# Idle gaps of TensorE filled with products nobody reads, a score step moved, eight small products folded away, and logits issued in pairs

## The chip, the cores and the metric

The kernel runs on the 8 cores of one Trainium2 chip. Every core runs the same program on its own window of the sequence: it gets all weights, and 512 tokens of which the last 64 are its own. No core sends anything to another. The metric is the device time of the slowest core in microseconds (us), the median over several executions; less is better.

## The reference

One decoder layer over 512 tokens of width 1024, in float32. Cut to what matters here:

```python
m = silu(c) @ w + b                                 # adaLN: shift, scale, gate, from one row c
h = rmsnorm(x) * (1 + scale) + shift
proj = h @ w_in                                     # -> q, k, v, index q/k/weights, s5 input, GLA parts, gates
# A: sparse attention. score(q, s) = sum over 8 index heads of w_h * relu(qi_h . ki_s)
score = einsum('bqh,bqhs->bqs', wb, relu(dots))     # causal; the top 128 keys of each query
p = softmax(q.k / 8 over the chosen keys); y_a = p @ v    # 8 heads of 64
# B: S5 state space layer (tables of powers, scan), gelu, GLU
# C: gated linear attention in chunks of 64, whose gate comes from a rank-16 projection
y = sum_i sigmoid(gate_i) * (y_i @ w_branch_i); x = x + gate * rmsnorm(y @ w_out)
h = rmsnorm(x) * (1 + scale) + shift                # a second adaLN
x = x + gate * rmsnorm((gelu(conv(h @ w_up)[0]) * conv(h @ w_up)[1]) @ w_down)
```

## The kernel before

Instructions and semaphore waits of each engine are written out by hand, so the order in the code is the order on the engine. The weights lie in HBM as "panels" of 1 MB (128 x 2048 float32). SyncE loads 36 early and 62 late panels, each into one of 16 places when that place's last reader is done; `panels` is the tensor, and `ring`, `r`, `h_hi`, `h_lo` and `highs` are the regions they land in.

TensorE's PSUM has 8 banks: four are "acc" banks used in turn (`acc(n)`, use n waits until use n-4 was copied), three are "side" banks (`side(n)`, use n waits until use n-3 was copied), and one is "slow". `then_inc` and `wait_ge` are the signals; `SIDE` and `ACC` number the uses.

The order of the stages on TensorE:

1. The eight token transposes per quarter of x, then the adaLN row `silu(c) @ w`: `gemv_panel` (L1518, `bank<-ring,cpad`), four 32-column products per panel. ScalarE copies the row to `gemv`, and `gemv_columns` (`bank<-ones,gemv`) turns it into columns, from which VectorE makes `mod` and scales h (L1118 to L1131).
2. `u_block`, the S5 input product. Each float32 weight is split in a high and a low part (`highs_r`, and `r_r` or `ring_r`), likewise h (`h_hi_r`, `h_lo_r`), and three fp32r products of 128x512 replace one of float32.
3. The index query (`SIDE["iq"]`), then `SIDE["lrik"]`: index key (three copies, 96 rows) and rank-16 features (16 rows) of all tokens, then `SIDE["iw"]`: the 8 index weights of the own tokens. S5 tables on VectorE run beside (`w1_table`, `w2_table`, then the powers `ph` in doubling steps m = 1 to 32).
4. The slabs k, v, q and more. `dots(h)` (`bank<-gemv_r,r_kv_r`) stands between pieces of the k slab. ScalarE takes its relu (`dots_relu`, L778), and VectorE adds it to `work` (`score`, L1189). relu h waits for score h-2, since two buffers are there; `dots(h)` waits for relu h-3. Between, TensorE makes rows of a second adaLN (`rows_of`, `folded`), whose bank "slow" ScalarE copies in the same queue as the relus.
5. Attention: for each of 8 heads a logits product (L1518, `bank<-r_kv,r_ph 64*128 64x512`; head h lies in partitions 0 to 63 or 64 to 127), VectorE's mask and maximum (L1401), ScalarE's exp (L888), four transposes (L1980), a copy, and the product with v (`values`). Other products (`gl0a` and so on: the gates; `gatt`, `kv`, `o`: the gated linear attention) stand in between.
6. Branches, output product, two norms (`sums` adds squares over partitions, `bank<-stat,mb`), then six `up` blocks and the `down` product.

## Time and profile before

| | us |
|---|---|
| runs (3): median; lowest; highest | 418.58; 417.73; 433.1 |
| the profiled execution: its own time; span of its slowest core (core 5) | 419.83; 418.1 |
| spans of the eight cores | 413.5 to 418.1 |
| core 5 busy: TensorE products; VectorE; ScalarE; GpSimd | 387.1; 216.3; 156.9; 64.2 |
| share of the chain that ended last: PE; DVE; DMA | 73%; 13%; 7% |
| mean granted TensorE clock, core 5 | 0.971 |

PE is TensorE, PEld its weight loads, DVE VectorE, ACT ScalarE, POOL GpSimd, SP SyncE. Busy time says that an engine had work under way; a wait ends with the engine or transfer named as its releaser. The clock is a share of 2.4 GHz. One float32 product stands as two records, one of fp32r or a transpose as one.

### The profile page before, as it was taken

Reading aid. Unit: us, or ns where it says so; the run is one execution under the profiler, and the core shown is the slowest. Engines: PE = TensorE matmul, PEld = TensorE weight load, DVE = VectorE, ACT = ScalarE, POOL = GpSimd, SP = SyncE. Lnnn points to the kernel's source line nnn. Section 1 sums busy time; section 2 is a strip of 40 time slices with the busy share of each in tenths; the row PEclk is TensorE's granted clock in tenths of the full one; section 3 lists DMA queues with packets and bytes.
Section 4 is the critical chain, followed back from the end, with each engine's and each line's share of the span. In section 5 each row is a group of like instructions: output and inputs, shape, how many; then the busy total and the mean of one; then the engine's idle time right before and its main releaser. Section 6 shows DMA issues by size and latency. Waiting matters only on the chain.

```text
span 418.1 us, 6758 instructions; the slowest of 8 cores (413.5 to 418.1 us)
## 1 busy us (share of the span) xinstructions
PE 387.1 (93%) x2693; PEld 215.7 (52%) x2693; DVE 216.3 (52%) x568; ACT 156.9 (38%) x293; POOL 64.2 (15%) x94
## 2 busy tenths in 40 slices
PE   0768999999799999999999999999996999999994
PEld 0535676777477665876633444555333333444531
DVE  1679399999998999963103210132313302334631
ACT  3833154542321114372246335553123204433730
POOL 1000325104006014748200000001400000000000
PEclk9966999999899999999999999999998799999999
DMA  7999996208846979363979999999999999999941
GB/s 195 308 345 325 332 324 223 103 0 169 234 121 215 279 259 288 135 230 113 294 212 319 333 342 334 348 302 319 330 328 335 324 314 344 332 332 347 311 168 25
DMA packets 21599, 109.66 MB, mean 262 GB/s; under 512 B 2336, under 2 KB 2480, under 8 KB 13888
## 3 DMA queue, kind: packets, MB, share of 16 engines
q1 hardware_dynamic: 19168, 103.03, 75.7%
q0 software_dynamic: 2256, 6.05, 6.0%
q8 instruction: 21, 0.34, 0.3%
q10 hardware_dynamic: 144, 0.15, 0.2%
q14 instruction: 10, 0.08, 0.1%
HBM read 106.47 MB, written 1.57 MB: 258 GB/s over the span
## 4 chain that ended last, share of the span: by engine, by line
PE 73%; DVE 13%; DMA 7%; issue 2%; ACT 2%; POOL 1%; SPq 1%; DVEq 0%; ACTq 0%
PE bank L1518 69%; DMA ring<-panels 7%; POOL ring_r L509 1%; PE bank L2070 1%; PE bank L1980 1%; PE bank L1646 1%; DVE r_tmp L1158 1%; DVE r L1163 1%; DVE r_tmp L1009 1%; DVE r_tmp L1008 1%; ACT r_tmp L913 1%; DVE r_tmp L1010 1%; DVE r_tmp L1011 1%; DVE r_tmp L1161 1%; DVE r L1164 1%
## 5 line engine op out<-in xcount | busy, mean ns | idle before, releaser
L1518 PE MATMUL bank<-h_hi_r,highs_r 128*128 128x512 f32 x80 | 34.0, 425 | 2.6 <-ACT h_hi_r L663 2.1
L1493 DVE SCALAR_TENSOR_TENSOR r_tmp<-r_u,cols_sb,r_tmp 128x64 f32<-128x64 f32 x88 | 20.9, 282 | 28.7 <-ACT r_tmp L976 27.2
L1518 PE MATMUL bank<-h_lo_r,highs_r 128*128 128x512 f32 x80 | 32.4, 406 | 0.1
L1518 PE MATMUL bank<-r,r_kv 128*32 128x256 f32 (+2 forms) x256 | 31.1, 449 | 0.6 <-ACT r_kv L663 0.6
L1518 PE MATMUL bank<-ring,r_s 128*32 128x256 f32 (+2 forms) x192 | 30.7, 472 | 0.0
L1518 PE MATMUL bank<-highs_r,h_hi_r 128*128 128x512 f32 (+1 forms) x72 | 28.4, 395 | 0.0
L663 ACT ACTIVATE r_ph<-bank 128x512 f32<-128x512 f32 (+2 forms) x21 | 10.8, 520 | 44.3 <-PE bank L1518 30.2
L1518 PE MATMUL bank<-highs_r,h_lo_r 128*128 128x512 f32 (+1 forms) x72 | 27.3, 379 | 0.0
L1518 PE MATMUL bank<-ring_r,h_hi_r 128*128 128x512 f32 (+1 forms) x72 | 27.2, 378 | 0.0
L1518 PE MATMUL bank<-ring,cpad 128*32 128x512 f32 x152 | 21.8, 652 | 5.8 <-DMA ring<-panels 3.4
L1518 PE MATMUL bank<-h_hi_r,ring_r 128*128 128x512 f32 x64 | 25.4, 396 | 0.2 <-DVE ring_r L1141 0.2
L509 POOL TENSOR_TENSOR ring_r<-ring,highs_r 128x512 fp32r<-128x512 f32 x16 | 21.2, 1354 | 23.2 <-ACT highs_r L663 23.2
L1518 PE MATMUL bank<-r_kv,r_ph 128*128 128x64 f32 (+2 forms) x96 | 23.7, 385 | 0.0
L663 ACT ACTIVATE highs_r<-ring 128x2048 fp32r<-128x2048 f32 (+1 forms) x12 | 17.7, 1479 | 15.8 <-DMA ring<-panels 15.8
L1401 DVE CUSTOM_DVE_ANT_0 r_tmp<-bank,mb 128x512 f32<-128x512 f32 x8 | 5.5, 691 | 33.4 <-PE bank L1518 33.4
L1518 PEld LDWEIGHTS bank<-r,r_kv 128*32 128x32 f32 (+2 forms) x256 | 13.2, 123 | 17.4 <-issue 13.6
L1518 PEld LDWEIGHTS bank<-h_hi_r,highs_r 128*128 128x128 f32 x80 | 15.8, 197 | 12.3 <-issue 8.0
L1518 PEld LDWEIGHTS bank<-ring,r_s 128*32 128x32 f32 (+2 forms) x192 | 11.5, 127 | 18.7 <-issue 16.8
L663 ACT ACTIVATE gemv<-bank 128x512 f32<-128x512 f32 x12 | 7.2, 597 | 37.0 <-PE bank L1518 30.9
L1518 PE MATMUL bank<-ring,r_kv 128*32 128x256 f32 (+1 forms) x168 | 20.9, 468 | 0.0
L663 ACT ACTIVATE r_kv<-bank 128x512 f32<-128x512 f32 (+1 forms) x16 | 9.2, 582 | 28.6 <-PE bank L1518 28.1
L1518 PEld LDWEIGHTS bank<-h_lo_r,highs_r 128*128 128x128 f32 x80 | 15.7, 196 | 4.2 <-DVE h_lo_r L1144 0.7
(356 smaller groups left out, 714.1 us busy)
## 6 DMA issues: line engine op xcount, KB each, us to landing
ring<-panels SPq DMA_DIRECT2D x48, 1024.0 KB, 13.6
r<-panels SPq DMA_DIRECT2D x24, 1024.0 KB, 23.0
h_hi<-panels SPq DMA_DIRECT2D x8, 1024.0 KB, 23.2
h_lo<-panels SPq DMA_DIRECT2D x8, 1024.0 KB, 22.0
highs<-panels SPq DMA_DIRECT2D x8, 1024.0 KB, 23.0
r<-x SPq DMA_DIRECT2D x4, 512.0 KB, 8.9
u_dram<-r_u POOLq DMA_DIRECT2D x1, 1024.0 KB, 5.6
r_u<-u_dram POOLq DMA_DIRECT2D x8, 128.0 KB, 9.5
```

Source lines behind the costliest of these rows:

```text
L509: eng.tensor_tensor(low_at(p)[:, cut], panel_at(p)[:, cut], high_at(p)[:, cut].bitcast(F32), ALU.subtract).then_inc(signal, 1)
L663: act.activation(dst, src, ACT.Copy, scale=scale).then_inc(signal, 1)
L913: act.activation((junk, junk_h)[i], src, ACT.Square, accum_out=stat[:, first + i:first + i + 1]).then_inc(y_sq, 1)
L1008: st.do(tt_(t[0], ar, br, ALU.mult))
L1009: st.do(tt_(t[1], ai, bi, ALU.mult))
L1010: st.do(tt_(t[2], ar, bi, ALU.mult))
L1011: st.do(tt_(t[3], ai, br, ALU.mult))
L1158: st.do(tt_(t[0], cT[:, 0], ar, ALU.mult))
L1161: st.do(tt_(t[3], cT[:, 1], ar, ALU.mult))
L1401: dve.tensor_tensor_reduce(logit[:, i % 2], side(n)[:, :], mb, -(DH ** -0.5), 3.0e38, ALU.add, ALU.min, amax[:, i:i + 1]).then_inc(side_ou ...
L1493: stt(cb[:, j % 2, r, q], uT[:, j % 2, r, q, 2 - back:2 - back + OWN], col("conv_w", (2 - back) * 2 * NF + ch), cb[:, j % 2, r, q], ALU.mu ...
L1518: ins = pe.matmul(dst, w, moving, start=start, stop=stop, **kw)
```

## The change

Four edits.

- `in_between` issues float32 products of the 128x128 identity with itself, whose result nobody reads: 3 before the last token transposes, 3, 9, 2, 2 and 8 around the first adaLN panels, 7 and 4 around the second norm's sum. Each group stands ahead of a wait of TensorE; the first three products also stand behind the wait for the scaled fourth quarter of x.
- The 8 index weights' columns join the key/rank product (120 columns instead of 112), for all tokens; their own 8 products go, and a transpose of 24 rows, behind the ScalarE copy (`ik_top`), brings them into the token layout.
- `score(2)` runs before the doubling step m = 16 instead of before m = 32.
- Logits of heads 2i and 2i+1 are issued one behind the other, and the probabilities of an odd head are transposed before the next pair. `s_use` and `pt_use` give the uses of the side banks in the new order.

```diff
--- before.py
+++ after.py
@@ -168,11 +168,11 @@
 
 def s_use(h):
 
-    return SIDE["att"] + max(2 * h - 1, 0)
+    return SIDE["att"] + 4 * (h // 2) + h % 2
 
 
 def pt_use(h):
-    return SIDE["att"] + min(2 * h + 2, 2 * HA - 1)
+    return SIDE["att"] + 4 * (h // 2) + 2 + h % 2
 
 
 class Steps:
@@ -296,7 +296,7 @@
 
 
         iq_tok = [v[:, 0:4 * RIK].rearrange("p (h r d) -> p h r d", h=4, r=3) for v in (qtok, work)]
-        ik3, lr = gemv_r[0:RIK, BW:2 * BW], grow[RIK:RIK + RANK, :]
+        ik3, lr, lr_iw = gemv_r[0:RIK, BW:2 * BW], grow[RIK:RIK + RANK, :], grow[RIK:RIK + RANK + HI, :]
         relu = tiles(r_kv[:, 2048:3072], 2)
         iqT = kv_r[0:RIK, 3072:4096].rearrange("p (h t) -> p h t", h=HI)
         k_sb, v_sb = tiles(r_kv[:, 0:2048], NB), tiles(r_kv[:, 2048:4096], NT)
@@ -756,8 +756,8 @@
             n = SIDE["lrik"]
             side_read(act, n)
             copy(ik3, side(n)[0:RIK, :], ik_top)
-            copy(lr, side(n)[RIK:RIK + RANK, :], ik_top)
-            side_copy(SIDE["iw"], iw[:, :], side(SIDE["iw"])[:, 0:HI], (HI * DI) ** -0.5)
+            copy(lr_iw, side(n)[RIK:RIK + RANK + HI, :], ik_top)
+            side_copy(SIDE["iw"], iw[:, :], side(SIDE["iw"])[:, RANK:RANK + HI], (HI * DI) ** -0.5)
             act.wait_ge(h_split, NK)
             act.wait_ge(h_kept, 1)
             for i in range(2):
@@ -1212,8 +1212,10 @@
                 src = (pc, ps)
             st.do(dve.tensor_copy(rho, mag.unsqueeze(2).broadcast_to([P, GP, NM])))
             for m in (1, 2, 4, 8, 16, 32):
-                if m == 32:
-                    for h in range(2, 5):
+                if m == 16:
+                    score(2)
+                elif m == 32:
+                    for h in range(3, 5):
                         score(h)
                 t = [r_tmp[:, 512 * i:512 * i + GP * m].rearrange("p (g m) -> p g m", g=GP) for i in range(4)]
                 a = [ph[:, cc, :, 0:m] for cc in range(2)]
@@ -1691,13 +1693,11 @@
 
             every = slice(0, BW)
 
-
-            def mod_rows_of(j):
-
-                if j == 3:
-                    pe.wait_ge(mod_rows, 1)
-                for half in range(2):
-                    gemv_panel(MOD_PANELS[2 * j + half], side(j))
+            def in_between(bank, count):
+
+                for _ in range(count):
+                    mm(bank[:, 0:P], ident[:, :], ident[:, :], True, True)
+
 
             def mod_columns(j):
                 pe.wait_ge(mod_rows, j + 1)
@@ -1707,6 +1707,8 @@
             for tt in range(NT):
                 pe.wait_ge(x_in[tt], 16)
                 pe.wait_ge(x_scaled, tt + 1)
+                if tt == NT - 1:
+                    in_between(slow, 3)
                 for b in range(2):
                     n = ACC["x"] + 2 * tt + b
                     acc_free(n)
@@ -1714,11 +1716,19 @@
                         ins = pe.transpose(acc(n)[:, P * k:P * k + P], xtok[:, tt, BW * b + P * k:BW * b + P * k + P], ident[:, :])
                     ins.then_inc(acc_done, 1)
             pe.wait_ge(c_silu, 1)
-            mod_rows_of(0)
+            gemv_panel(MOD_PANELS[0], side(0))
+            in_between(slow, 3)
+            gemv_panel(MOD_PANELS[1], side(0))
+            in_between(slow, 9)
             gemv_panel(MOD_PANELS[2], side(1))
             mod_columns(0)
+            n = ACC["u"]
+            acc_free(n)
+            in_between(acc(n), 2)
             gemv_panel(MOD_PANELS[3], side(1))
+            in_between(acc(n), 2)
             mod_columns(1)
+            in_between(acc(n), 8)
 
             def u_block(half, k, a):
 
@@ -1765,11 +1775,7 @@
             pe.wait_ge(small_here, 32)
             n = SIDE["lrik"]
             for k in range(NK):
-                mm(side(n)[0:RIK + RANK, :], small[:, k, 0:RIK + RANK], hT[:, k], k == 0, k == NK - 1,
-                   side_done if k == NK - 1 else None)
-            n = SIDE["iw"]
-            for k in range(NK):
-                mm(side(n)[:, 0:HI], hT[:, k, TILE:T], small[:, k, RIK + RANK:RIK + RANK + HI], k == 0, k == NK - 1,
+                mm(side(n)[0:RIK + RANK + HI, :], small[:, k], hT[:, k], k == 0, k == NK - 1,
                    side_done if k == NK - 1 else None)
             side_copied(pe, SIDE["iq"])
             pe.wait_ge(iq_half, 1)
@@ -1780,7 +1786,9 @@
                     ins = pe.transpose(acc(n)[0:RIK, P * h:P * h + P], iq_tok[i][:, h].rearrange("p r d -> p (r d)"),
                                        ident[:, :])
                 ins.then_inc(acc_done, 1)
-
+            part = slice(RIK, RIK + RANK + HI)
+            pe.wait_ge(ik_top, 2)
+            pe.transpose(side(SIDE["iw"])[:, 0:RANK + HI], grow[part, TILE:T], ident[part, part]).then_inc(side_done, 1)
 
             pe.wait_ge(s5_tables, 1)
             pe.wait_ge(cpair_ready, 4)
@@ -1965,26 +1973,32 @@
                     mm(slow[:, DH * h:DH * h + DH], probT[:, h % 2, P * j:P * j + P], v_sb[:, j, DH * h:DH * h + DH],
                        j == 0, j == NT - 1, pv_done if h == HA - 1 and j == NT - 1 else None)
 
+            def probs_turned(h):
+
+                n = pt_use(h)
+                side_free(n)
+                pe.wait_ge(p_ready, h + 1)
+                for j in range(NT):
+                    ins = pe.transpose(side(n)[:, P * j:P * j + P], prob[:, h % 2, P * j:P * j + P], ident[:, :])
+                ins.then_inc(side_done, 1)
+
             for i in range(HA + 1):
-                if i < HA:
-                    n, half = s_use(i), slice(DH * (i % 2), DH * (i % 2) + DH)
-                    side_free(n)
-                    mm(side(n)[:, :], qT[half, i // 2], k_sb[half, i // 2], True, True, side_done)
+                if i % 2 == 0 and i:
+                    probs_turned(i - 1)
+                if i % 2 == 0 and i < HA:
+                    for h in (i, i + 1):
+                        n, half = s_use(h), slice(DH * (h % 2), DH * (h % 2) + DH)
+                        side_free(n)
+                        mm(side(n)[:, :], qT[half, h // 2], k_sb[half, h // 2], True, True, side_done)
                 for part in filler.get(i, ()):
                     gla(part)
-                if 1 <= i <= HA:
-                    n = pt_use(i - 1)
-                    side_free(n)
-                    pe.wait_ge(p_ready, i)
-                    for j in range(NT):
-                        ins = pe.transpose(side(n)[:, P * j:P * j + P], prob[:, (i - 1) % 2, P * j:P * j + P], ident[:, :])
-                    ins.then_inc(side_done, 1)
+                if i % 2 and i < HA:
+                    probs_turned(i - 1)
                 if i >= 2:
-                    h = i - 2
-                    if h == 0:
+                    if i == 2:
                         slow_copied(pe, SLOW["fold6"])
-                    side_copied(pe, pt_use(h))
-                    values(h)
+                    side_copied(pe, pt_use(i - 2))
+                    values(i - 2)
 
 
             def gate_rows(i):
@@ -2038,7 +2052,10 @@
             rows_of(7, 0)
             sums(SIDE["norm"], 32, 2, 2)
             rows_of(7, 1)
+            acc_free(ACC["h2T"])
+            in_between(acc(ACC["h2T"]), 7)
             sums(SIDE["norm"] + 1, 20, 2, 4)
+            in_between(acc(ACC["h2T"]), 4)
             for b, (src, count) in enumerate(((h2n, 4), (h2n_h, 2))):
                 pe.wait_ge(h2_norm, b + 1)
                 turn(ACC["h2T"] + b, src, count)
```

The order on PE behind the second adaLN panel, before (`ring,cpad` are products of a panel, `ones,gemv` those that turn the row into columns, `h_hi_r,highs_r` would come next):

```order
L1518 MATMUL bank<-ring,cpad 32x512 [waits panel_in2]
L1518 MATMUL bank<-ring,cpad 32x512 x3
L1518 MATMUL bank<-ones,gemv 128x1 [waits mod_rows]
L1518 MATMUL bank<-ones,gemv 128x1 x3
L1518 MATMUL bank<-ring,cpad 32x512 [waits panel_in3]
L1518 MATMUL bank<-ring,cpad 32x512 x3
L1518 MATMUL bank<-ones,gemv 128x1 [waits mod_rows]
L1518 MATMUL bank<-ones,gemv 128x1 x3
```

The same place in the changed kernel (`bank<-ident` are the products that nobody reads):

```order
L1520 MATMUL bank<-ring,cpad 32x512 [waits panel_in2]
L1520 MATMUL bank<-ring,cpad 32x512 x3
L1520 MATMUL bank<-ones,gemv 128x1 [waits mod_rows]
L1520 MATMUL bank<-ones,gemv 128x1 x3
L1520 MATMUL bank<-ident 128x128 [waits acc_out0]
L1520 MATMUL bank<-ident 128x128
L1520 MATMUL bank<-ring,cpad 32x512 [waits panel_in3]
L1520 MATMUL bank<-ring,cpad 32x512 x3
L1520 MATMUL bank<-ident 128x128 x2
L1520 MATMUL bank<-ones,gemv 128x1 [waits mod_rows]
L1520 MATMUL bank<-ones,gemv 128x1 x3
L1520 MATMUL bank<-ident 128x128 x8
```

Two and two of them stand around the fourth panel and eight before the wait for h; another nine stand directly ahead of these rows, before the wait for the third panel.

The order on DVE at the doubling step m = 16 (`r_tmp<-r_ph,sc`, 256 columns), before (`work<-r_kv,iw,work` is a score step):

```order
L1013 TENSOR_TENSOR r_ph<-r_tmp 128x16x16
L1014 TENSOR_TENSOR r_ph<-r_tmp 128x16x16
L1223 TENSOR_TENSOR sc<-sc 128x16
L1224 TENSOR_TENSOR sc<-sc 128x16
L1225 TENSOR_TENSOR sc<-sc 128x16
L1227 TENSOR_TENSOR sc<-sc 128x16
L1228 TENSOR_SCALAR sc<-sc 128x16
L1189 SCALAR_TENSOR_TENSOR work<-r_kv,iw,work 128x512 x3
L1008 TENSOR_TENSOR r_tmp<-r_ph,sc 128x512
```

The same place in the changed kernel:

```order
L1189 SCALAR_TENSOR_TENSOR work<-r_kv,iw,work 128x512
L1008 TENSOR_TENSOR r_tmp<-r_ph,sc 128x256
L1009 TENSOR_TENSOR r_tmp<-r_ph,sc 128x256
L1010 TENSOR_TENSOR r_tmp<-r_ph,sc 128x256
L1011 TENSOR_TENSOR r_tmp<-r_ph,sc 128x256
L1013 TENSOR_TENSOR r_ph<-r_tmp 128x16x16
L1014 TENSOR_TENSOR r_ph<-r_tmp 128x16x16
L1225 TENSOR_TENSOR sc<-sc 128x16
L1226 TENSOR_TENSOR sc<-sc 128x16
L1227 TENSOR_TENSOR sc<-sc 128x16
L1229 TENSOR_TENSOR sc<-sc 128x16
L1230 TENSOR_SCALAR sc<-sc 128x16
```

The first of the three score steps went ahead of the table step; the other two still follow it.

The order on PE in attention behind the first products of the gated linear attention (`r_s,r`), before (`ident,r_tmp` are the transposes of probabilities, `r_kv,r_ph 128x512` a logits product, `bank<-r` the next part of the linear attention):

```order
L1518 MATMUL bank<-r_s,r 128x128 [waits acc_out2]
L1518 MATMUL bank<-r_s,r 128x128
L1980 MATMUL bank<-ident,r_tmp 128x128 [waits p_ready,side_out1]
L1980 MATMUL bank<-ident,r_tmp 128x128 x3
L1518 MATMUL bank<-r_kv,r_ph 128x512 [waits side_out2]
L1518 MATMUL bank<-r 64x128 [waits acc_out3,acc_out2,acc_out1,acc_out0]
L1518 MATMUL bank<-r 64x128 x7
```

The same place in the changed kernel:

```order
L1520 MATMUL bank<-r_s,r 128x128 [waits acc_out2]
L1520 MATMUL bank<-r_s,r 128x128
L1982 MATMUL bank<-ident,r_tmp 128x128 [waits p_ready,side_out1]
L1982 MATMUL bank<-ident,r_tmp 128x128 x3
L1982 MATMUL bank<-ident,r_tmp 128x128 [waits p_ready,side_out2]
L1982 MATMUL bank<-ident,r_tmp 128x128 x3
L1520 MATMUL bank<-r_kv,r_ph 128x512 [waits side_out0]
L1520 MATMUL bank<-r_kv,r_ph 128x512 [waits side_out1]
L1520 MATMUL bank<-r 64x128 [waits acc_out3,acc_out2,acc_out1,acc_out0]
```

The transposes of the odd head came forward, and two logits products stand directly behind each other, in two side banks.

## Rows read from the trace of the kernel before

**Rows 1.** Cores: span, mean granted clock of two cores

```profile
core 3: 416.7 us, clock 0.969
...
core 5: 418.1 us, clock 0.971
```

**Rows 2.** Windows, core 5: busy and count by engine, clock, DMA share, GB/s

```profile
24.80:38.50 13.70, 10.79 (x36) 7.19 (x36) 11.87 (x40) 4.98 (x9) 0.00 (x0) 0.50 1.01 333
35.00:38.40 3.40, 3.40 (x9) 2.64 (x8) 3.40 (x7) 1.07 (x3) 0.00 (x0) 0.50 1.01 325
57.00:60.40 3.40, 3.40 (x17) 2.81 (x16) 3.37 (x9) 0.88 (x1) 0.18 (x1) 1.00 0.97 330
51.10:95.00 43.90, 43.57 (x277) 31.75 (x277) 42.77 (x97) 20.22 (x34) 10.57 (x13) 1.00 0.48 162
...
110.40:113.50 3.10, 3.10 (x11) 1.25 (x12) 3.00 (x6) 1.82 (x3) 0.00 (x0) 0.50 0.93 386
...
218.20:290.00 71.80, 71.80 (x535) 34.98 (x535) 15.76 (x41) 35.76 (x61) 0.55 (x1) 1.00 1.00 328
...
321.80:328.60 6.80, 5.72 (x17) 2.31 (x18) 3.77 (x13) 3.59 (x11) 0.00 (x0) 0.50 1.01 341
...
404.30:412.30 8.00, 7.97 (x38) 2.43 (x34) 0.00 (x0) 0.00 (x0) 0.00 (x0) 1.00 0.00 0
```

**Rows 3.** Timeline of PE at the adaLN panels: start, length, idle before and releaser

```profile
18.07 1.06 PE L1518 MATMUL bank<-ring,cpad 128*32 128x512 f32 x8
...
26.51 1.93 PE L1518 MATMUL bank<-ring,cpad 128*32 128x512 f32 x8
...
29.16 1.87 PE L1518 MATMUL bank<-ones,gemv 128*128 128x1 f32 x8 [0.72 <-ACT gemv L663]
...
33.09 0.77 PE L1518 MATMUL bank<-h_hi_r,highs_r 128*128 128x512 f32 x1 [2.07 <-ACT h_hi_r L663]
```

**Rows 4.** Timeline of DVE at the first use of the adaLN columns

```profile
31.13 0.17 DVE L1118 TENSOR_TENSOR mod<-bank,cols_sb 128x8 f32<-128x8 f32 x1 [1.24 <-PE bank L1518]
```

**Rows 5.** Timeline of PE at the index weights and the transposes behind

```profile
75.37 1.85 PE L1518 MATMUL bank<-r_ph,r_kv 128*128 128x8 f32 x16
77.07 0.62 PE L1780 MATMUL bank<-ident,qtok 128*96 128x128 f32 x4
```

**Rows 6.** Timeline of DVE, ACT and PE from score 2 to the v slab

```profile
106.03 0.43 DVE L1008 TENSOR_TENSOR r_tmp<-r_ph,sc 128x256 f32<-128x256 f32 x1
...
108.84 2.46 DVE L1189 SCALAR_TENSOR_TENSOR work<-r_kv,iw,work 128x512 f32<-128x512 f32 x3
...
109.68 0.60 ACT L778 ACTIVATE r_kv<-bank 128x512 f32<-128x512 f32 x1 [4.99 <-DVE work L1189]
...
110.40 1.94 PE L1518 MATMUL bank<-ring,cpad 128*32 128x512 f32 x8 [2.21 <-ACT fmod L663]
...
118.02 2.28 DVE L509 TENSOR_TENSOR ring_r<-ring,highs_r 128x2048 fp32r<-128x2048 f32 x1
...
119.40 0.59 ACT L778 ACTIVATE r_kv<-bank 128x512 f32<-128x512 f32 x1
...
122.95 0.48 PE L1518 MATMUL bank<-highs_r,h_hi_r 128*128 128x512 f32 x1
```

**Rows 7.** Timeline of PE: a logits product alone, four of 64 rows

```profile
218.19 1.12 PE L1518 MATMUL bank<-r_kv,r_ph 64*128 64x512 f32 x2
219.25 5.52 PE L1518 MATMUL bank<-ring,r_s 128*64 128x512 f32 x48
...
232.22 0.72 PE L1518 MATMUL bank<-r_s,r 64*128 64x128 f32 x8
232.87 0.66 PE L1980 MATMUL bank<-ident,r_tmp 128*128 128x128 f32 x4
```

**Rows 8.** Timeline of PE at the second norm and the first up product

```profile
321.45 0.75 PE L1518 MATMUL bank<-stat,mb 128*128 128x1 f32 x4 [1.89 <-ACT r_tmp L913]
...
326.54 2.93 PE L1518 MATMUL bank<-ring,r_kv 128*64 128x512 f32 x8
```

## The prediction

> **What bounds the kernel now.** I read the cores first: all eight lie within 5 us and the slowest is core 5 [rows 1], so every stage is read there and the slowest of eight decides. Then the windows [rows 2]: PE is busy nearly throughout, so a microsecond that PE saves counts wherever PE ends the waits, and the clock column shows where its work is dear. It is at 1.2 GHz from 24.8 to 38.5, at 110.4 to 113.5 and from 321.8 to 328.6, and 2.4 GHz in the long stretches. In 3.4 us PE runs 9 products of 512 columns at the low level and 17 at the high one (both counts take in what overlaps the edge), which is 0.43 and 0.23 us each. Two other limits stand beside PE. VectorE is busy 42.8 of the 43.9 us from 51.1 to 95, and its order of table steps runs on to the v slab. The DMA engines are full from 218 on (share 1.00), so the late panels come at a fixed pace whatever PE does; but they are all there by 404.3, where PE still has 8.0 us of products to do [rows 2].
>
> **Early fill (24.8 to 51).** The clock fell after PE had done one panel between two waits for DMA, and the identity products fill those waits. The trace has no float32 product of 128x128 by itself. From below, one with 128x128 weights and 8 columns takes 1.70/8 = 0.21 us, from 75.37 to 77.07 [rows 5]; from above, a quarter of a float32 product of 512 columns that takes 1.06 [rows 7], 0.27. I take 0.21, since neither change of row halves stands between them. The 27 early ones are then 5.8 us of PE time, 9 of them 1.9 us, spread over waits for panels, for ScalarE's copy and for h; none stands before something that is ready earlier, if the clock holds. What holding it gives: the panel at 26.51 takes 1.93 us against 1.06 at 18.07, and the columns at 29.16 1.87, so half of that too [rows 3]. The columns would be there near 29.2 instead of 31.03. But VectorE ends its own tables only at 29.9: it idled just 1.24 us before its first use of them [rows 4]. So h and the first product at 33.09 [rows 3] come 1.2 us earlier, not 1.9. Of the 12 products of the first block, three are paced by VectorE's splits; the other nine save 9 x (0.43 - 0.23) = 1.8, and a last piece 0.1. Sum **3.1 us**. The second adaLN half, from which VectorE's long chain starts at 51.1, follows on PE directly, so VectorE gets all 3.1.
>
> **Index weights.** The eight products go (1.70 us [rows 5]), the 512-column ones keep their length with 120 columns for 112, and a wait for ScalarE's copy (0.3 us) and a transpose of 24 rows (0.1 to 0.2) come in: PE gains about 1.2 and I take 1.0. Queued behind that wait are the S5 lag products, which wait for nothing else. VectorE is the bound here, so alone this is worth nothing at the end; it is slack for PE.
>
> **Score 2 ahead.** Now VectorE reaches score 2 at 108.84, ScalarE's relu 4 starts at 109.68, the copy of bank "slow" follows, and only then PE goes on at 110.40, idle 2.21 us before and at the low clock after: 1.94 us for four products that take 1.06 elsewhere [rows 3, 6]. The doubling step that stood ahead of it takes 2.8 us, from 106.03 to 108.84 [rows 6], so relu and copy come 2.8 us earlier and release PE near 107.6; PE is there at 108.2 - 1.0 = 107.2. So PE waits 0.4 instead of 2.2, keeps its clock (0.9 saved on the panel, 0.5 on the products behind), and is 2.8 + 1.4 = 4.2 us early, the 1.0 above within it. It doesn't keep that. VectorE's total up to the v slab is unchanged: score 5 ends where the low part of the first v panel starts, and that ends at 118.02 + 2.28 = 120.3 [rows 6]. Relu 7 waits for score 5 (it now starts at 119.40 and could at 118.15), and behind it in ScalarE's queue is the copy that releases PE's columns ahead of the v slab, at about 119.5. PE, 4.2 early, is there near 117.7, stands idle some 1.8 us, needs 0.9 for the columns and starts the v slab at about 120.5 instead of 122.95 [rows 6]: **2.4 us**. What is late next there is VectorE. From the v slab on PE leads to 218 and all of it is passed on; the late loads start when PE frees their places, so they come 3.1 + 2.4 = 5.5 us earlier too.
>
> **Logits in pairs.** A logits product alone takes PE from 218.19 to 219.25, 1.06 us, on 64 of 128 rows [rows 7]. Two on different row halves and different banks should run side by side: four products of 64 rows and 128 columns, two on each half, take 0.65 us from 232.22 to 232.87 [rows 7] where four in a row would take 4 x 0.21 [rows 5] plus the same change-over of 0.1. So the bounds are 0 gain and a full 1.06 per pair; I take the full one, 4 x 1.06 = **4.2 us**, since this row has the same two halves and two banks. PE was never idle in this stage [rows 2], so it counts. The new order puts the odd head's four transposes ahead of the pair. They wait for ScalarE's exp, which has a whole iteration of fillers (7 us) more than it needs.
>
> **Second norm.** Between the two sums PE idles 1.89 us and the clock falls [rows 8]. Seven products (1.5 us) fit into that, four (0.85) into the next wait, both with 0.3 to 0.4 to spare. Gained: of 5.7 busy us at the low level [rows 2] the transposes and one row product on the path save 1.3 before the first up product at 326.54 [rows 8], and the products until 328.6 half of 2.06: **2.3 us** on core 5.
>
> **The limit of the late stage.** The last two terms, 6.5 us, move PE against the loads, not with them. The last panel's products take 1.7 us (8 of the 38 records, 8.0 us [rows 2]), so PE can be no more than 8.0 - 1.7 = 6.3 us earlier against the loads. The sum is 3.1 + 2.4 + 6.3 = **11.8 us**.
>
> **Against which time.** The profiled execution took 419.83, 1.25 above the median, so 419.83 - 11.8 = 408.0 becomes 406.8 against the median. Core 3 [rows 1] and the others lose time in the same places in other shares, so they come to nearly the same end, and the slowest of eight near-equal ones is a little worse: **407.0**.
>
> **Rivals.**
> - *The early fill doesn't hold the clock.* Against it: the low clock came behind waits that are now mostly filled. For it: transposes and narrow products stand between, and cores have other phases. Then identity products cost 0.43 each, nine take 3.9 us against a wait of 2.7, and the early 3.1 shrink to about 0; and the late 2.3 may fall to 1: 407 + 3.1 to 4.1, **410.5**.
> - *A new fall of the clock before the v slab.* PE stands 1.8 us there in place of 2.2 at 110. One stretch like 110.4 to 113.5 costs half of 3.4: **408.7**.
> - *The pair doesn't run side by side.* The bound above: 4.2 less, but the late limit no longer binds (0.2): **411.0**.
> - *Slower: the pair order waits for ScalarE.* In each pair PE's queue now holds the odd head's transposes, both logits and a filler behind one exp. If exp is late, PE stands with everything behind it, and the exp functions change tables (sigmoid, gelu) between heads. It decides when the four waits come to more than 11.8 us, 3 us each; at 4 us each, 407 + 16 = **423**. Against it: ScalarE is busy 35.8 of 71.8 us in that stage [rows 2].
>
> The Trainium skill ("TensorE: Matmul & The Clock Gate", Part 1, the warning on the peak-current limiter) speaks against filling: once three cores of a die run dense products, the die is held at 13/16 of the clock. By it, more dense work on eight cores would slow all products. This trace disagrees: with all eight cores at work the clock is 1.00 through 71.8 us of uninterrupted products [rows 2].
>
> In rows, the course that the fill costs clock elsewhere has this price: each 3.4 us at the low level runs 9 products in place of 17, which costs 1.6 us, so 7 or 8 such stretches more undo the 11.8. I give it 1 in 100, within the slower case.
>
> **Chances and range.** Forecast 0.58 (its own range 405 to 409.5); clock not held early 0.17; new fall 0.15; no side by side 0.06; slower or about as before 0.04. The best end, with no late limit and faster other cores, is about 404. The range 404 to 411 leaves out about 2 in 10. A measurement here tells from no change about 2%, which is 410.2. Forecast, new fall and half of the first rival lie below it: faster 0.82, same 0.15, slower 0.03.
>
> **What would show it.** Clock 1.00 from 18 to 108 (fill right); the first u product near 31.9 and VectorE's second adaLN half near 48; the panel behind `dots(5)` with a wait for `fmod` of at most 0.6 us; a wait of 1 to 2 us before the v slab, ended by ScalarE or VectorE; two logits products starting within 0.05 us; the first up product 3.1 + 2.4 + 4.2 + 1.3 = 11.0 us earlier; and waits for `panels` in `down`. Clock 0.50 at 25 to 38, or starts of the paired logits 0.5 us apart, would make the sum wrong.

## The result and the profile after

| | forecast | measured |
|---|---|---|
| time of the changed kernel | 407.0 us (404 to 411) | 413.26 us, median of 4 (412.01 to 414.21) |
| ratio to the kernel before | 0.972 | 0.9867, 95% interval [0.9844, 0.989] |
| profiled execution | 419.83 to 408.0 us | 419.83 to 414.14 us |
| core 5, span | 418.1 to 406.3 us | 418.1 to 409.7 us |
| slowest core | 5, with the others near it | 7, 412.4 us |

The kernel is 1.3% faster: by the ratio 5.6 us of 418.58 (the two medians differ by 5.3), about half of the 11.8 forecast, and the time lies outside the range. The interval excludes no change, but by the prediction's own bound of 2% this still counts as the same, to which it gave 0.15. In the runs of the experiments one or both dies often ran long stretches at a lower clock, so medians of whole runs there don't compare; I compare stages and spans of cores whose clock was not held down.

The cores again come first (span, mean granted clock), to be held against [rows 1]:

```profile
core 1: 406.4 us, clock 0.997
...
core 5: 409.7 us, clock 0.994
...
core 7: 412.4 us, clock 0.984
```

Every core's clock is higher than before (0.969 to 0.974 there). Core 1 ends at the 406.3 that was forecast for core 5, but by luck: it got there from 416.0 and not from 418.1. The cores now lie 6 us apart, and the last has the lowest clock. Splitting each span at five marks (VectorE's second adaLN half, the first product of the v slab, the first logits product, the first turn of h2 into columns, the end) says where the time came from. In us gained against the kernel before, from the starts of those rows:

| stretch | forecast | core 5 | core 7 |
|---|---|---|---|
| start to second adaLN half | 3.1 | 3.14 | 2.72 |
| second half to v slab | 2.4 | 0.75 | 1.25 |
| v slab to first logits | 0 | 1.13 | 0.24 |
| first logits to turns of h2 | 4.2 | 0.84 | -2.46 |
| turns of h2 to the end | 2.3 | 2.50 | 1.59 |
| sum | 12.0, capped at 11.8 | 8.36 | 3.34 |

The windows of core 5, in the columns of [rows 2], show the clock. It was 0.50 at 24.8 to 38.5 and at 321.8 to 328.6; both places are at 1.00 now, and a new stretch at 0.50 stands ahead of the v slab:

```profile
24.80:38.50 13.70, 11.81 (x70) 7.92 (x71) 13.04 (x43) 4.99 (x9) 0.00 (x0) 1.00 1.00 353
115.00:118.40 3.40, 3.40 (x62) 3.28 (x57) 3.19 (x4) 1.07 (x3) 0.00 (x0) 0.50 1.03 296
218.20:290.00 71.80, 70.64 (x560) 35.71 (x552) 16.33 (x43) 31.95 (x57) 4.68 (x11) 1.00 1.00 335
311.00:320.00 9.00, 8.42 (x61) 4.82 (x52) 5.06 (x16) 4.79 (x18) 0.00 (x0) 1.00 1.00 336
```

In the third row PE, which was never idle in these 71.8 us before, is idle 1.16 us.

PE and VectorE of core 5 in the early part, which answer to [rows 3, 4]. The nine identity products stand as x18, two records each:

```profile
20.76 2.27 PE L1520 MATMUL bank<-ident 128*128 128x128 f32 x18
...
26.15 1.06 PE L1520 MATMUL bank<-ring,cpad 128*32 128x512 f32 x8 [0.58 <-DMA ring<-panels]
...
27.93 1.05 PE L1520 MATMUL bank<-ones,gemv 128*128 128x1 f32 x8
...
31.73 0.47 PE L1520 MATMUL bank<-h_hi_r,highs_r 128*128 128x512 f32 x1 [0.85 <-ACT h_hi_r L663]
```

```profile
29.77 0.17 DVE L1118 TENSOR_TENSOR mod<-bank,cols_sb 128x8 f32<-128x8 f32 x1
```

An identity product costs 0.25 us, panel and columns take half their time of before, and VectorE, which idled 1.24 us, now uses the columns straight behind its own table: the limit that the prediction named.

PE of core 5 behind the sixth index head and up to the v slab, to be held against [rows 6]:

```profile
104.26 1.07 PE L1520 MATMUL bank<-ring,cpad 128*32 128x512 f32 x8 [0.28 <-ACT fmod L663]
...
113.61 1.06 PE L1520 MATMUL bank<-ring,cpad 128*32 128x512 f32 x8 [2.12 <-DMA ring<-panels]
...
117.93 1.26 PE L1520 MATMUL bank<-ones,gemv 128*128 128x1 f32 x8
119.06 0.48 PE L1520 MATMUL bank<-highs_r,h_hi_r 128*128 128x512 f32 x1
```

The wait for `fmod` is down from 2.21 to 0.28 us. On this core a weight panel then comes 2.12 us late, and behind it the clock falls. On core 0 the wait of the forecast stands instead; VectorE, ScalarE and PE there:

```profile
113.33 0.75 DVE L1189 SCALAR_TENSOR_TENSOR work<-r_kv,iw,work 128x512 f32<-128x512 f32 x1
114.00 2.28 DVE L509 TENSOR_TENSOR ring_r<-ring,highs_r 128x2048 fp32r<-128x2048 f32 x1
```

```profile
114.18 0.60 ACT L778 ACTIVATE r_kv<-bank 128x512 f32<-128x512 f32 x1 [2.71 <-DVE work L1189]
114.67 0.59 ACT L663 ACTIVATE gemv<-bank 128x512 f32<-128x512 f32 x1
```

```profile
115.31 1.05 PE L1520 MATMUL bank<-ones,gemv 128*128 128x1 f32 x8 [1.33 <-ACT gemv L663]
```

Score 5 releases relu 7, relu 7 stands ahead of the copy, and the copy releases PE, as the prediction had it. The wait is 1.31 to 1.33 us on cores 0, 2, 4 and 6, where 1.8 was forecast; on cores 1, 3, 5 and 7 a panel comes late first, by 0.52 to 2.12 us.

Then the attention. PE of core 5, the four pairs of logits (x4: two heads, two records each), and the wait for the exp of head 7:

```profile
213.17 1.13 PE L1520 MATMUL bank<-r_kv,r_ph 64*128 64x512 f32 x4
...
227.82 1.44 PE L1520 MATMUL bank<-r_kv,r_ph 64*128 64x512 f32 x4
...
245.34 1.12 PE L1520 MATMUL bank<-r_kv,r_ph 64*128 64x512 f32 x2
246.90 1.12 PE L1520 MATMUL bank<-r_kv,r_ph 64*128 64x512 f32 x2 [0.44 <-ACT r_ph L663]
...
264.89 1.83 PE L1520 MATMUL bank<-r_kv,r_ph 64*128 64x512 f32 x4
...
277.18 0.63 PE L1982 MATMUL bank<-ident,r_tmp 128*128 128x128 f32 x4 [0.72 <-ACT r_tmp L888]
```

and ScalarE's copy of head 2's turned probabilities, behind a gelu that itself stands behind the gate copies:

```profile
245.30 1.12 ACT L865 ACTIVATE r_u<-r_s 128x128 f32<-128x128 f32 x4
246.22 0.63 ACT L663 ACTIVATE r_ph<-bank 128x512 f32<-128x512 f32 x1
```

The first pair takes 1.13 us in all. The third takes 2.7, since its second product needs the side bank that this copy empties, and the copy ends at 246.85. The second and fourth overlap in part. The 1.16 us that PE is idle are the 0.44 for this copy and the 0.72 for the exp of head 7. On core 7 the clock falls right behind the third pair, here as a window and in PE's rows:

```profile
248.90:255.70 6.80, 6.80 (x26) 2.83 (x24) 0.86 (x2) 3.79 (x8) 0.00 (x0) 0.50 0.99 342
```

```profile
246.44 1.12 PE L1520 MATMUL bank<-r_kv,r_ph 64*128 64x512 f32 x2 [0.44 <-ACT r_ph L663]
...
251.87 3.68 PE L1520 MATMUL bank<-highs,r_s 128*64 128x512 f32 x8
```

The eight products at 251.87 take 1.94 us on core 5. The stretch from logits to h2 takes 104.26 us on seven cores and 107.40 on core 7.

Last, PE of core 5 at the second norm, which answers to [rows 8]:

```profile
313.78 1.83 PE L1520 MATMUL bank<-ident 128*128 128x128 f32 x14
315.74 0.61 PE L1520 MATMUL bank<-stat,mb 128*128 128x1 f32 x4
...
319.19 1.08 PE L1520 MATMUL bank<-ring,r_kv 128*64 128x512 f32 x4
```

### The profile page after: what moved, and what is told of

It reads as the page before. It is cut to its first block, busy times and chain, and to the rows that moved or that the text cites. A ratio compares the mean times of both kernels' runs of the same rounds, so it can differ in the third digit from the quotient of the medians.

```text
span 412.4 us, 6880 instructions; the slowest of 8 cores (406.4 to 412.4 us)
## 1 busy us (share of the span) xinstructions
PE 390.6 (95%) x2754; PEld 221.5 (54%) x2754; DVE 212.6 (52%) x568; ACT 156.7 (38%) x293; POOL 64.8 (16%) x94
## 4 chain that ended last, share of the span: by engine, by line
PE 71%; DVE 19%; issue 3%; ACT 3%; DMA 2%; SPq 0%; DVEq 0%; ACTq 0%
PE bank L1520 67%; DMA r<-x 2%; DVE work L1189 1%; DVE r_tmp L1008 1%; PE bank L2087 1%; DVE r_tmp L1011 1%; DVE r_tmp L1010 1%; DVE r_tmp L1009 1%; DVE r_tmp L1158 1%; PE bank L1648 1%; DVE r L1163 1%; DVE r_kv L1131 1%; ACT r_tmp L913 1%; DVE h_lo_r L1144 1%; DVE r_tmp L1161 1%
## 5 line engine op out<-in xcount | busy, mean ns | idle before, releaser
L1520 PE MATMUL bank<-h_hi_r,highs_r 128*128 128x512 f32 x80 | 33.0, 412 | 1.5 <-ACT h_hi_r L663 1.5
L1520 PE MATMUL bank<-r_kv,r_ph 128*128 128x64 f32 (+2 forms) x96 | 21.9, 387 | 0.4 <-ACT r_ph L663 0.4
L1520 PE MATMUL bank<-ring,cpad 128*32 128x512 f32 x152 | 20.0, 604 | 1.4 <-DMA ring<-panels 1.1
L1520 PE MATMUL bank<-ring,r_kv 128*32 128x256 f32 (+1 forms) x168 | 19.9, 455 | 0.0
L663 ACT ACTIVATE r_kv<-bank 128x512 f32<-128x512 f32 (+1 forms) x16 | 9.2, 581 | 25.7 <-PE bank L1520 24.8
L1520 PEld LDWEIGHTS bank<-highs_r,h_hi_r 128*128 128x128 f32 x72 | 13.5, 188 | 8.3 <-issue 5.1
```

The source lines that it names most:

```text
L663: act.activation(dst, src, ACT.Copy, scale=scale).then_inc(signal, 1)
L1520: ins = pe.matmul(dst, w, moving, start=start, stop=stop, **kw)
```

## The experiments

Two theories stood against each other. **Bank theory:** the pairs are worth their 4.2 us, but the second product waits for ScalarE's copy of its side bank, and this wait lets the clock fall on some cores. **Rival:** pairs don't run side by side beside other work, and the falls have another cause. "Logits to h2" is one stretch throughout, from the first logits product to the first turn of h2.

**e1, the pairs alone.** The kernel before with `s_use`, `pt_use` and PE's attention loop of the change.

> The kernel before, with the attention order of the changed kernel alone (two logits products behind one another). Forecast theory (the pairs run side by side and each saves its 1.06 us): the stretch from the first logits product to the turns of h2 falls from about 105.1 to 100.9 us, and the kernel is 4.2 us faster. Bank theory (from the changed kernel's trace: the second product of pairs 2 to 4 waits for ScalarE's copy of the side bank of the even head's turned probabilities, 0.3 to 1.1 us): only the first pair is whole, the stretch falls by 0.5 to 1.2 us and the kernel by about 1 us, which the timing can hardly tell from none; starts of a pair: 0.0 us apart in the first, 0.2 to 1.6 in the others.

Logits to h2: 107.38, 104.66, 104.67 and 104.55 us on cores 0 to 3, against 104.94 to 105.36 before. Core 0 has the clock at 0.50 for 6.8 us from 252.9. Those four cores span 416.3 us in the mean of six executions, the kernel before 415.3 in seven on the same chip. Cores 1 to 3 gain 0.3 to 0.8 us in the stretch (0.7 to 0.8 against the cores of before on which the norm's fall of the clock began as early as here, 105.34 to 105.36), and no gain is to be seen at the end. (The 1 us more isn't all this edit's: in the profiled execution cores 2 and 3 had 15 us at 0.81 behind it.)

**e2, the pairs undone.** The changed kernel with the old attention.

```diff
-    return SIDE["att"] + 4 * (h // 2) + h % 2
+    return SIDE["att"] + max(2 * h - 1, 0)
...
-                if i % 2 == 0 and i < HA:
-                    for h in (i, i + 1):
+                if i < HA:
```

> The changed kernel with the attention order of the kernel before; all else as changed. Forecast theory: 4.2 us slower than the changed kernel, 417.5 us. Bank theory: the pairs are worth 0.7 to 1 us on most cores and cost core 7 the 3.4 us of a clock fall at 249 us, so this kernel takes 412 to 414 us, and core 7's stretch from logits to h2 is 105 us instead of 107.4, with no clock below 1.00 in it.

Cores 0 to 3: 104.95, 104.94, 104.95, 104.95 us, all at 1.00, and a span of 409.0 in the mean. So the pairs gain 0.7 us on a core that keeps its clock and lose 2.4 on one that doesn't. The expected whole time can't be read from this run.

**e3, the even heads turned early.** PE turns the probabilities of heads 2, 4 and 6 ahead of the filler of their step (those of head 0 behind its first filler), and ScalarE copies them ahead of its own filler.

```diff
+                if i % 2 and 1 < i < HA:
+                    probs_turned(i - 1)
                 for part in filler.get(i, ()):
+                    if part == "gatt":
+                        probs_turned(0)
                     gla(part)
-                if i % 2 and i < HA:
-                    probs_turned(i - 1)
```

> The changed kernel, with the turns of each even head's probabilities put ahead of the filler of their step, and ScalarE's copy of them ahead of ScalarE's filler, so that the side bank is long free when a pair's second product comes. Bank theory: all four pairs start within 0.05 us; the pairs take 1.06 us each instead of 1.37, 2.61 and 1.76, so the stretch from logits to h2 falls by 2.5 us on core 5 (104.25 to about 101.7), and the kernel takes 410 to 411 us against 413.3. Rival (the halves run side by side only when the array has nothing else in flight): pairs 2 to 4 keep 1.4 to 1.8 us and the stretch falls by under 1 us. Second rival: the wait moves to the turns of the odd heads, which then wait for exp on ScalarE.

Cores 0 to 3 take 101.94, 101.93, 101.94, 101.94 us: 2.3 us less than the changed kernel, 3.0 less than without pairs. All four pairs take 1.13 us from start to end, and none of these cores shows a clock below 1.00 in it. Their span is 406.2 us in the mean, 2.8 less than in e2. The bank theory holds and the rival falls. Left were a wait of 0.34 us for the copy of head 5's turned probabilities and one of 0.28 for the exp of head 7.

**e9, head 7's exp early too.** On ScalarE both now stand ahead of the sigmoid, on VectorE the minimum of head 7 ahead of the gated product.

```diff
+                if i == HA - 2:
+                    side_copy(pt_use(i - 1), probT[:, (i - 1) % 2])
+                    exp(HA - 1)
                 for part in filler.get(i, ()):
...
```

> The kernel with the even heads' turns early, and besides: VectorE's minimum of head 7 ahead of the gated product, ScalarE's copy of head 5's turned probabilities and its exp of head 7 ahead of the sigmoid. Theory (the last two waits of the attention, 0.34 and 0.28 us, are ScalarE's order alone): the stretch from logits to h2 falls from 101.94 to 101.3 us, no gap over 0.25 us in it up to the outputs. Rival (the sigmoid, now later, delays the gated product and what follows): a new wait of 0.5 us or more at the turn of the gated product, and no gain.

100.88 to 100.91 us on all eight cores, 0.4 less than expected. Neither wait is left, and the rival's wait didn't come. The two waits cost more than their idle time: from start to start the products around them stood 1.34 and 1.29 us apart in e3 and 0.84 without a wait, 0.5 us more each. PE's pairs and one of the copies on core 5:

```profile
211.97 1.13 PE L1528 MATMUL bank<-r_kv,r_ph 64*128 64x512 f32 x4
...
226.77 1.13 PE L1528 MATMUL bank<-r_kv,r_ph 64*128 64x512 f32 x4
...
244.03 1.13 PE L1528 MATMUL bank<-r_kv,r_ph 64*128 64x512 f32 x4
...
262.07 1.13 PE L1528 MATMUL bank<-r_kv,r_ph 64*128 64x512 f32 x4
```

```profile
237.21 0.60 ACT L663 ACTIVATE r_ph<-bank 128x512 f32<-128x512 f32 x1 [4.39 <-PE bank L1990]
```

The copy that the third pair needs is done at 237.8, 6 us ahead of it. Its one execution with all cores undisturbed took 408.66 us; the lowest of the changed kernel's was 412.01. That is one execution against several.

**e13, the same attention in the kernel before.**

> The kernel before with the attention alone changed: logits in pairs, the even heads' turns early on PE and ScalarE, and head 7's exp ahead of the sigmoid. Theory (the forecast's 4.2 us hold where the side bank is free): the stretch from logits to h2 takes 100.9 to 101.0 us instead of 104.95 on every undisturbed core; the kernel is 3 to 4 us shorter than the kernel before. Rival (the gain is there only with the other parts, which shift the attention against its loads): 102 us or more.

Cores 5 to 7 take 100.88 to 100.89 us, 4.06 less than the 104.95 of before. The other five take 101.20 to 101.30: there the clock falls at 313 to 314 us, in the second norm's wait of 1.89 us, just ahead of the turns. Its cores that kept their clock span 411.2 us in the mean (8 of them), those of the kernel before on the same chip 415.5 (16), so the gain is there at the end too. The forecast's term was right for pairs whose bank is free, and the stretch didn't need the other parts of the change.

**e12, the wait filled.** The changed kernel, with four identity products between the two logits products of the third pair.

```diff
+                        if h == 5:
+                            acc_free(ACC["o"])
+                            in_between(acc(ACC["o"]), 4)
                         side_free(n)
```

> The changed kernel with four products on the identity (0.5 to 1 us) between the two logits products of heads 4 and 5, where PE otherwise waits 0.44 us for ScalarE's copy. Theory (that wait, beside the lone half-array products and the small products behind it, is what lets the clock fall to 0.50 for 6.8 us at about 248 us on one core in three, 3.1 us a time): no core falls there; undisturbed cores show 104.2 to 104.8 us from logits to h2, all of them. Rival (the small products behind the pair do it alone): some cores still fall and take 107.4.

PE of core 0, and its window behind:

```profile
247.12 1.16 PE L1520 MATMUL bank<-ident 128*128 128x128 f32 x8
248.21 1.12 PE L1520 MATMUL bank<-r_kv,r_ph 64*128 64x512 f32 x2
```

```profile
248.00:256.00 8.00, 8.00 (x47) 3.43 (x46) 1.74 (x6) 5.48 (x11) 0.00 (x0) 1.00 1.01 341
```

All eight cores take 104.82 to 104.86 us and none falls, with the small products behind the pair as they were. The fill costs 0.6 us more than the wait did. By the counts that follow, eight cores would be spared by chance once in 18 executions, so this run alone doesn't show the wait to be the cause; together with the kernels that have no wait there it does.

**The changed kernel once more**, to count.

> The changed kernel once more, to count its clock falls beside the better version. Theory (where a pair's second product waits, a core in three falls to 0.50 for 6.8 us at about 248 us and takes 107.4 us from logits to h2 instead of 104.3): 1 to 5 of the undisturbed cores of the profiled execution show it, and the slowest core of eight is among them, at 411 to 413 us. Rival (the falls of the other kernels came from their edits): none shows it and the slowest core lies under 410.5.

Cores 1 and 4 fell at about 247 us (107.38 and 107.27), the other six took 104.25 to 104.26. The slowest of the four cores that ended undisturbed was core 4 with 411.2 us; the three beside it had 406.3 to 409.8. Over all profiled executions in which PE waits inside the third pair (these two, e1, e4 to e8), 17 of 56 cores fell there. Where it doesn't wait (before, e2, e3, e9 to e14) none of 64 did. Cores held at 0.81 in that stretch are left out of both. At 17 in 56, and if the cores fall independently of each other, which isn't shown, eight are all spared once in 18 executions (0.70 to the eighth).

**e4, score 2 back**, between the steps of 16 and 32.

> The changed kernel with VectorE's score product of head 2 back behind the table step of 16, beside those of heads 3 and 4. If the moved score is worth its term: PE waits 2 to 2.5 us more before the v slab on the cores where VectorE's chain ends last, and the kernel takes about 415.5 us. Rival (the wait for folded gate rows and the clock fall at 115 us decide in any case): the start of the v slab moves by less than 1 us and the time stays at 413 us.

From the second adaLN half to the v slab cores 0 to 3 take 70.21, 71.82, 71.71 and 71.77 us, the changed kernel 69.0. PE stands 3.2 to 3.3 us for `fmod`. But the stretch behind gives 0.3 to 1.6 back (94.13 against 94.4 to 95.7), so on three of the four cores the term is 1.1 to 2.4 us, where 2.4 was forecast. In the mean of the cores it is 1.4 us over both stretches (165.5 against 164.1).

**e5, the early fill undone.** All 27 early identity products are taken out.

> The changed kernel without the products on the identity between the early adaLN panels; the rest as changed. Forecast term (the fill is worth 3.1 us, all of it kept to the end): clock 0.50 from about 21 to 38 us again, VectorE's second adaLN half 3.1 us later, and every core 3.1 us longer. Rival (the gain is partly given back before the v slab, where ScalarE's copy behind the fifth score already ends last): the start of the v slab moves by only 1 to 2 us and the kernel is 1 to 2 us longer.

The clock is 0.50 again from 20 to 23 on for 13.7 to 17.1 us on all cores, the second adaLN half comes at 49.5 to 52.1 instead of 46.4 to 49.9, and from there to the first logits product it takes 164.4 us in the mean, the changed kernel 164.1. The mean of the second halves differs by 2.9 us. In two executions no core was held back, and there the cores span 412.4 us in the mean, against 408.6 in the four of the changed kernel (on another chip): 3.8 us, so all of it is kept. The rival, 1 to 2 us, falls.

**e6, the index weights undone.**

> The changed kernel with the index weights in their own 16 narrow products again. Forecast term: PE runs 1.0 us longer before the k slab, and the kernel is up to 1.0 us longer where nothing else ends last. Rival (the new wait of 0.42 us for ScalarE's copy and the lags at the v slab eat it): the sixth index head starts 0.5 to 1.0 us later but the v slab, bound by VectorE's chain, and the end move by under 0.3 us.

PE of core 5 there, and of the changed kernel in the second fence:

```profile
70.94 1.85 PE L1520 MATMUL bank<-r_ph,r_kv 128*128 128x8 f32 x16
...
73.63 1.96 PE L1520 MATMUL bank<-r,r_u 128*32 128x128 f32 x64
```

```profile
73.67 0.24 PE L1791 MATMUL bank<-ident,grow 24*128 24x24 f32 x1 [0.42 <-ACT grow L663]
73.83 1.96 PE L1520 MATMUL bank<-r,r_u 128*32 128x128 f32 x64
```

Against their second adaLN halves (46.79 and 48.08) the lag products start after 26.84 us with the weights undone and 25.75 us with them: PE gains 1.1, as forecast. The v slab doesn't move: 68.95 to 69.09 us behind that half on six cores. On cores 4 to 7 PE then waits 0.34 to 0.41 us for the folded rows and on cores 0 to 3 not at all (there a panel comes late by 0.55 to 2.40), instead of mostly 0.7 to 1.3, and on seven of eight cores the stretch behind takes 94.1 to 94.9 instead of up to 95.7. The changed kernel takes 94.89 us there in the mean, this one 94.49. So the edit made a wait longer. Ahead of the v slab the clock fell on four of eight cores, and here on one. Over all kernels with the changed order there (the changed kernel twice, e2, e3, e5, e7, e9, e12) it fell on 24 of 56 cores, and at that rate one or none of eight comes up by chance once in 13. Over both stretches the difference is 0.2 us, less than single cores differ, and on another chip. No gain is to be seen; a loss is likely but not shown.

**e7, the norm fill undone.**

> The changed kernel without the 11 products on the identity between the sums of the second norm. Forecast term 2.3 us, of which 1.3 before the first up product and 1.0 in the up stage: the stretch from the turns of h2 to the first up product takes 3.3 us instead of 1.8, the up stage 66.0 instead of 65.0, with the clock at 0.50 for 3.4 to 6.8 us around 310 to 320 us; the kernel is 2.3 to 2.5 us longer. Rival (the down panels end last anyway): the end moves by under 1 us.

Core 4, which ran undisturbed to the end, has the old waits of 1.89 and 1.07 us, and the first up product at half speed:

```profile
312.69 0.61 PE L1520 MATMUL bank<-stat,mb 128*128 128x1 f32 x4 [1.89 <-ACT r_tmp L913]
314.37 1.54 PE L1648 MATMUL bank<-ident,r_kv 128*128 128x128 f32 x6 [1.07 <-DVE r_kv L1449]
...
317.63 2.69 PE L1520 MATMUL bank<-ring,r_kv 128*64 128x512 f32 x6
```

From the turns of h2 to the end it takes 94.99 us against 92.31, core 5 93.89: 1.6 to 2.7 us, and 2.3 were forecast. No wait for panels came in the down products.

**e8, the masked tables later.** What next bounds the start of the v slab?

```diff
-            for cc in range(2):
-                st.do(tt_(ph[:, cc], ph[:, cc], vblk[:, :]...))
             score(5)
             lows(PAN["v"], 1)
+            for cc in range(2):
+                st.do(tt_(ph[:, cc], ph[:, cc], vblk[:, :]...))
```

> The changed kernel with VectorE's two products of the tables with the block mask (2.3 us) put behind the fifth score and the low part of the first v panel, instead of ahead. If VectorE's order is what now ends last before the v slab: ScalarE's relu of head 7 and its copy of the folded rows come 1.5 to 2.3 us earlier, the wait of 0.7 to 1.3 us ahead of the folded columns goes, the clock stays at 1.00 at 115 us, and the v slab starts 1.4 us earlier (after the first score by 12.7 us instead of 14.0): 1.4 to 2 us shorter per core. Rival (the state products in the v slab, or its split panels, then end last): the same start is given back by a wait of 1 to 2 us inside the v slab, and the time stays.

The v slab starts 67.3 to 68.0 us behind the second adaLN half instead of 69.0, and no core falls at 115 us. But PE then waits 1.0 to 1.7 us inside the slab, on core 0:

```profile
119.93 1.15 PE L1520 MATMUL bank<-r_u,r 128*64 128x64 f32 x32 [1.72 <-DVE r_tmp L1254]
```

The sum of the stretches before and behind is 163.4 to 164.0 us, 163.6 in the mean, against 163.3 to 165.1, 164.1 in the mean: the rival held for all but 0.5 us. And five of eight cores fell at 247 us.

**e10 and e11, the state products later.** PE's second half of them stands one token block later in the slab. e10 has the edits of e3 and e8 besides, and e11 adds e9's.

```diff
-                if tt == 0:
-                    if half:
-                        folded(3)
-                    else:
-                        states(1)
+                if tt == 1 and not half:
+                    states(1)
+                if tt == 0 and half:
+                    folded(3)
...
```

> The kernel with the even heads' turns early, with VectorE's two masked-table products behind the low part of the first v panel, and PE's second half of the state products one token block later in the v slab (behind 24 products instead of 12). Theory (both waits of PE around the v slab's start were VectorE's order): the wait of 1.2 to 1.7 us inside the slab goes, no clock fall at 115 us; from the first score to the first logits product 107.2 us instead of 108.7 to 109.8; 1.5 to 2.5 us shorter per core than the kernel with the early turns. Rival: the low part of the second v panel, or the split panels of gk, end last and give it back.

> Both of the two edits above in one kernel, as the candidate for the best: 0.6 us and 1.5 to 2.5 us add up, 409 to 410 us on an undisturbed chip against 413.3 of the changed kernel, and no core with the clock at 0.50 between 40 us and the last norm. Rival (all edits' gains meet the transfers of the late weights): the stretch of the down products grows or waits for panels, and the sum is under 1.5 us.

> The best version so far beside the changed kernel on one chip: each undisturbed core 4 to 5 us shorter on average (3.4 from the attention, 0.9 from the v slab, none of the falls at 248 us), the slowest of eight 6 to 8 us shorter, 404 to 406 us of span. Rival: the late weights end last and the cores gain under 3 us.

From the second adaLN half to the logits it is 162.4 to 163.1 us in e10 and 162.4 to 162.8 in e11. That is 0.9 us less than the better cores of the changed kernel and up to 2.6 less than the others; against the undisturbed cores of e3 it is 1.3 us in the mean, where 1.5 to 2.5 were expected of e10. A wait of 0.65 us for GpSimd came up at 145 us. e11 reaches the turns of h2 at 310.3 to 312.0 us and the changed kernel at 314.1 to 320.1: 5.7 us in the mean, 8.1 for the slowest core. In the second run of the same kernel (e14) no core was undisturbed to the end in the profile; the stretch from logits to h2 took 100.88 to 100.90 on all eight. Over its executions the cores that kept their clock span 404.3 us in the mean (12 of them); on the same chip those of the changed kernel span 409.3 (22) and those of the kernel before 415.5 (16). So an undisturbed core is 5.0 us shorter, as expected. (e11's ratio of whole times, 0.9708, sets executions with cores at a clock share of about 0.93 to 0.95 on both sides against each other, so it doesn't stand beside the 0.9867.) One of the 12 took 407.2, which speaks against the 404 to 406 us expected for the slowest of eight. It is the best of these kernels, though no execution of it had all its cores undisturbed.

## Why the prediction was off, step by step

- **Early fill: right.** 3.14 of 3.1 us on core 5, and 3.2 in the mean of the eight cores. Single cores gained 0.5 to 5.7, so the hit within 0.04 on core 5 is luck and the mean is not. Identity products cost 0.25 instead of 0.21, which changed nothing. Two cores (6 and 7) fell to 0.50 for 3.4 us at 33.4 and 33.9, where no fill stands; their second halves came at 49.9 and 49.4, up to 3.5 later than the others'.
- **Index weights: right on PE.** 1.1 us of PE time and nothing at the v slab, as forecast. That PE then waits longer at the next wait, and that the clock can fall there, was not weighed; by e6 this may cost 0.2 to 0.4 us.
- **Score 2 ahead: mechanism right, size too large.** By e4 it is worth 1.4 us in the mean, not 2.4. Wait down to 0.28 us, the new wait ended by ScalarE and VectorE. The two stretches around the v slab gave 1.88 us on core 5 and 1.49 on core 7 for 2.4. Core 7, like cores 0, 1 and 6, had no fall of the clock at 110 before, so it had less to gain: its stretch took 70.13 us before, where cores 2 to 5 took 71.6 to 71.7. The rest went into waits for a weight panel (2.12 us on core 5, 1.07 on core 7), which the prediction put at nothing, and into its rival "a new fall of the clock before the v slab", given 0.15: it came on cores 0 and 4 to 6, and where it reached into the slab the stretch behind took 95.7 us instead of 94.4.
- **Logits in pairs: the failed step.** "Two on different row halves and different banks should run side by side" is true (1.13 us for both). "I take the full one, 4 x 1.06" rests on rows in which both banks were free, and even those show 0.65 us for four products where, by the prediction's own figures, four in a row take 0.94 and full overlap would give about half; that the full gain is there came out only with e3. The prediction checked who releases the transposes ahead of the pair and never who empties the bank of its second product. The bank was in hand: `side_free(s_use(i + 1))` asks for the bank used three uses earlier, which is the even head's `pt_use`, copied by ScalarE behind a filler. Instead of 4.24 us the pairs gave 0.7 to 0.84, less 3.1 on each core that fell. On core 7 that is -2.46, so 6.7 of the 8.7 us by which core 7 misses the forecast sum lie here.
- **Second norm: right.** 2.50 of 2.3 on core 5; the others, whose falls of before were shorter or began earlier, 1.5 to 1.9.
- **The late limit: wrong, and without effect.** No core of the changed kernel waits for a panel in the down stage, nor does one of e9, whose core 5 has 4.2 + 2.5 = 6.7 us of late terms, more than the limit of 6.3. That the loads moved along because they start when PE frees their places is argued, not shown.
- **The slowest of eight.** That the others "come to nearly the same end" was the second mistake. With two or three places where a core falls or doesn't, the last core tends to be one that fell at several: core 7 fell twice (33.9 and 248.9), and it ends 2.7 us behind core 5.
- **The rival "slower: the pair order waits for ScalarE"** had the right engine and half of the instructions. An exp held PE up once, for 0.72 us at head 7; the copy, which it didn't name, held it up for 0.44 us and kept three of the four pairs from running wholly side by side. It asked for 3 us at each pair; PE's idle time came to 1.16 us in all.

## What to carry to other kernels

When products are moved together to run side by side, follow the output bank of each back through the ring to the copy that empties it, and find that copy's place in its engine's queue. The input's release is only half of the check. A short wait on TensorE between half-filled work is worth more than its length: 0.44 us cost 3.1 us on 3 of 10 cores here, and of eight cores one is nearly always hit. An edit that only brings an engine earlier to a wait that another ends gains nothing, and the longer wait may cost clock behind it (24 of 56 cores against 1 of 8 here, which chance could still give).

## What the runs showed of the hardware

Two logits products on different row halves and banks take 1.13 us together. One behind the other they would take 2.18, an estimate from [rows 7] (1.06 to the next product's start, and 1.12 for the second). The Trainium skill ("TensorE: Matmul & The Clock Gate", Part 3, on packing small matmuls) has several products run at once in the same array when each takes its own part of it, and these rows agree.

The clock knows a third level. In e11 core 0 ran the up and down stages at 0.81 and core 4 of the same execution at 1.00 (windows, columns as in [rows 2]):

```profile
320.00:400.00 80.00, 80.00 (x595) 31.16 (x593) 25.34 (x106) 29.28 (x77) 0.00 (x0) 0.81 0.87 292
```

```profile
320.00:400.00 80.00, 78.90 (x653) 31.64 (x649) 25.64 (x107) 30.37 (x81) 0.00 (x0) 1.00 0.92 305
```

From the turns of h2 to the end that is 108.81 us against 92.31, and it came in executions of nearly every kernel, the one before included. The Trainium skill ("TensorE: Matmul & The Clock Gate", Part 1, the warning on the peak-current limiter), which the prediction set aside at 1 in 100, names this level, and says that it takes a whole die. The rows agree with the level and not with the die: in e11 cores 6 and 7 were held too (0.954 in the mean), while 4 and 5, on the same die, kept 1.00 to the end; e7 shows the same pairs, e10 cores 0 and 1 free beside 2 and 3. What decides whether an execution is held stays open. The changed kernel's first profile shows none of it, so it has no part in the miss of the prediction.
